# An early split of x, the heads' norms inside the attention, the gated norm spread over the gates, and constant products in the pauses

**Trace summary.** How to read it: one execution, slowest core, us unless ns; L and a number is a source line. 1 busy time by engine, 2 the same in 40 slices (tenths; PEclk the granted TensorE clock), 3 DMA queues, 4 the chain that set the end, 5 groups by cost and what they waited for, 6 DMA issues and landing times.

```text
span 2000.1 us, 30495 instructions
## 1 busy us (share of the span) xinstructions
PE 1878.6 (94%) x12663; PEld 1431.8 (72%) x12663; DVE 1082.9 (54%) x2167; ACT 741.0 (37%) x1218; POOL 50.1 (3%) x76
## 2 busy tenths in 40 slices
PE   6899969999899999899887998899999999999997
PEld 3897569999898999898777998544544544445443
DVE  1855698877887787698757566422122222212213
ACT  2434545443444444465454433222222222222212
POOL 0000000000000000000116000000000000000000
PEclk9999989999999999999988999999999999999999
DMA  7546346777676887355433555578787787878782
GB/s 291 189 146 231 140 168 231 264 258 259 239 230 211 268 268 255 114 184 163 153 101 121 164 177 218 195 299 362 290 347 309 312 337 266 358 298 354 298 328 85
DMA packets 91595, 474.15 MB, mean 237 GB/s; under 512 B 10033, under 2 KB 13233, under 8 KB 73025
## 3 DMA queue, kind: packets, MB, share of 16 engines
q1 hardware_dynamic: 87776, 464.95, 64.2%
q0 software_dynamic: 1312, 4.23, 0.7%
q10 hardware_dynamic: 2368, 3.02, 0.4%
HBM read 546.58 MB, written 1.08 MB: 274 GB/s over the span
## 4 chain that ended last, share of the span: by engine, by line
PE 85%; DVE 9%; ACT 3%; DMA 1%; issue 1%; POOL 0%; ACTq 0%; DVEq 0%; POOLq 0%
PE bank L1013 16%; PE bank L570 14%; PE bank L571 13%; PE bank L572 13%; PE bank L1036 9%; PE bank L1045 5%; PE bank L1000 4%; DVE arena L1464 3%; DVE wlo L1451 2%; PE bank L743 1%; DMA xT<-in_xT 1%; DVE arena L1455 1%; PE bank L763 1%; PE bank L776 1%; PE bank L594 1%
## 5 line engine op out<-in xcount | busy, mean ns | idle before, releaser
L570 PE MATMUL bank<-low,whi 128*128 128x256 f32 (+1 forms) x1664 | 489.2, 294 | 39.7 <-DVE wlo L1451 21.9
L572 PE MATMUL bank<-low,wlo 128*128 128x256 f32 (+1 forms) x1664 | 483.6, 291 | 0.0
L1451 DVE TENSOR_TENSOR wlo<-raw,whi 128x1024 fp32r<-128x1024 f32 x310 | 372.7, 1214 | 166.1 <-ACT whi L1084 165.7
L571 PE MATMUL bank<-low,whi 128*128 128x256 f32 x1536 | 440.5, 287 | 0.0
L1084 ACT ACTIVATE whi<-raw 128x1024 fp32r<-128x1024 f32 x310 | 320.0, 1043 | 240.5 <-PE bank L572 236.6
L570 PEld LDWEIGHTS bank<-low,whi 128*128 128x128 f32 x1664 | 326.0, 196 | 44.8 <-issue 25.6
L572 PEld LDWEIGHTS bank<-low,wlo 128*128 128x128 f32 x1664 | 325.6, 196 | 2.5
L571 PEld LDWEIGHTS bank<-low,whi 128*128 128x128 f32 x1536 | 301.3, 196 | 0.1
L1088 ACT ACTIVATE work<-bank 128x256 f32<-128x256 f32 (+1 forms) x215 | 84.9, 399 | 469.0 <-PE bank L1013 297.2
L571 PE MATMUL bank<-top,whi 128*128 128x256 f32 (+1 forms) x800 | 234.4, 293 | 0.0
L570 PE MATMUL bank<-top,whi 128*128 128x256 f32 x672 | 194.4, 289 | 12.6 <-DVE top L1455 12.6
(11 more groups left out here) (289 smaller groups left out, 2692.1 us busy)
## 6 DMA issues: line engine op xcount, KB each, us to landing
raw<-in_tiles SPq DMA_DIRECT2D x302, 512.0 KB, 4.2
arena<-in_exp_in SPq DMA_DIRECT2D x48, 2048.0 KB
raw<-in_raw_tiles SPq DMA_DIRECT2D x98, 512.0 KB, 4.4
arena<-in_exp_down SPq DMA_DIRECT2D x48, 1024.0 KB
raw<-in_exp_in SPq DMA_DIRECT2D x24, 2048.0 KB, 7.9
split_f<-in_exp_in SPq DMA_DIRECT2D x24, 2048.0 KB
raw<-in_exp_down SPq DMA_DIRECT2D x24, 1024.0 KB, 8.0
nsq<-in_exp_down SPq DMA_DIRECT2D x24, 1024.0 KB
```

The source lines that it names most:

```text
L570: e.matmul(o, ah, bh, start=first, stop=False)
L571: e.matmul(o, ah, bl, start=False, stop=False)
L572: return e.matmul(o, al, bh, start=False, stop=last)
L1451: e.tensor_tensor(lo, w_raw(n), hi.bitcast(F32), ALU.subtract).then_inc(*mark("s_wlo", ("lo", n)))
```

**Timings so far.**

- median of 3 runs: 2007.54 us (2002.66 to 2010.35)
- profiled execution, its time: 2001.95 us
- profiled execution, its span: 2000.1 us
- TensorE matmul busy: 1878.6 us (94%), 12663 instructions
- VectorE busy: 1082.9 us (54%)
- ScalarE busy: 741.0 us (37%)
- GpSimd busy: 50.1 us (3%)
- mean granted TensorE clock: 0.975

**Task.**

```python
# both networks: shift, scale and gate of every norm come from a condition vector
mod = silu(c) @ ada_w[i] + ada_b[i]
h = rmsnorm(x, norm1_g[i]) * (1 + sc1) + sh1
hc = rmsnorm(ctx, norm1_g[i]) * (1 + csc1) + csh1
q from h; k, v from concat(hc, h)               # h @ wqkv, 1,024 x 3,072
p = softmax(s[..., 0]) - lam * softmax(s[..., 1])
o = p @ v                                        # 8 heads of 128
y = (rmsnorm(o, subln_g) * (1 - lam_init)) @ wo  # a norm for each head
x = x + g1 * y
x = x + g2 * swiglu(modulate(rmsnorm(x, norm2_g[i]), sh2, sc2))
...
z, xbc, dt_raw, xp, gts = split(u @ w_in)
y = ssd(silu(conv(xbc)), dt) + D_skip * xs
y = rmsnorm(y * silu(z)) over 8 groups of 256    # the gated norm
mixed = (sigmoid(g_ssd) * (y @ w_br_ssd) + sigmoid(g_pool) * (pool(xp) @ w_br_pool)) @ w_out
...
shared = (silu(u @ ws_gate) * (u @ ws_up)) @ ws_down
h = h + g2 * (routed experts + shared)
```

**Modification.**

- At the start, x is loaded ahead of the constants, with x and ctx laid out by the host so that a partition's eight chunks are contiguous. The squares of x are summed over the chunks on VectorE, those of ctx on GpSimd, and one product each replaces eight. The scale and shift of two chunks are applied, and the two chunks split, as soon as their part of the modulation vector is there. The first weight tile is loaded ahead of the last four tiles of the modulation. The norm of ctx moves into the `q` stage.
- In the attention, a head's square, its product with the constant matrix and its root are made within the loop; the last two heads follow behind the loop, and the `da_wo` products begin with the first chunks. The first four `da_wo` tiles are split ahead of the attention.
- The gated norm's sums over partitions follow the third and fourth block of `xp`, and its refinement and split are spread over the blocks of `gt`.
- The state space's cumulative sum and its transposition move in between the `xbc` blocks.
- At the shared expert, the second factor, the low parts and the last two weight splits move from VectorE to ScalarE and GpSimd.
- `warm(n)` issues n constant products of 128x128 by 128x512 float32, whose result nobody reads: 35 in all, at the start and at the norms between the stages.

The diff, cut to its core:

```diff
                 load_early(r)
             place = {x: i for i, x in enumerate(LABELS)}
-            frees = [(place["w", max(0, m - NRAW - AHEAD)], 0, m) for m in range(len(WT))]
+            frees = [(place["w", max(0, m - NRAW - AHEAD)], 0, m) for m in range(1, len(WT))]
             frees += [(place["att", max(0, r - 8) // 2] if r >= 4 else place["w", STAGE["k"][0]], 2, r) for r in range(2 * N_UNIT)]
             frees += [(place[RAW_AT[max(0, r - NASIS)]] if r >= NASIS else -1, 1, r) for r in range(len(RAW))]
             for _, ring, n in sorted(frees):
...
                 e.memset(unit_row[i], 0.0).then_inc(*mark("s_pool", ("rows 0", i)))
+            w.wait_ge(*at("sq", "c"))
+            for n in (4, 2, 1):
+                if n < 4:
+                    w.wait_ge(*at("csq", 2 * n))
+                e.tensor_tensor(csq[:, 0:n, :], csq[:, 0:n, :], csq[:, n:2 * n, :], ALU.add).then_inc(*mark("s_pool", ("csq", n)))
...
+            w.wait_ge(*at("free", "e_in", 0))
+            w.wait_ge(*at("free", "e_in", 1))
+            e.tensor_tensor(gate_tmp[0], up_e, gate_tmp[0], ALU.mult).then_inc(*mark("s_pool", ("hidf",)))
+            m = STAGE["e_out"][0]
+            w.wait_ge(*at("hi", m))
+            e.tensor_tensor(w_split(m)[1], w_raw(m), w_split(m)[0].bitcast(F32), ALU.subtract).then_inc(*mark("s_pool", ("lo", m)))
+            w.wait_ge(*at("hidEhi"))
+            e.tensor_tensor(hidE.lo, three(gate_tmp[0], 2), hidE.hi.bitcast(F32), ALU.subtract).then_inc(*mark("s_pool", ("hidE",)))
+            m = STAGE["e_out"][1]
+            w.wait_ge(*at("hi", m))
+            e.tensor_tensor(w_split(m)[1], w_raw(m), w_split(m)[0].bitcast(F32), ALU.subtract).then_inc(*mark("s_pool", ("lo", m)))
...
+
+            warmed = [0]
+
+            def warm(n):
+
+                o = take(w, "warm", warmed[0])
+                for i in range(n):
+                    ins = e.matmul(o[:, :], ident, const[:, 2 * P:2 * P + 512], start=True, stop=True)
+                ins.then_inc(*mark("s_matmul", ("free", "warm", warmed[0])))
+                warmed[0] += 1
...
-            def mean_all(tag, src, ones, key):
+            def mean_all(tag, src, key):
+
+                w.wait_ge(*at("ones", 1.0 / P))
                 w.wait_ge(*at(*key))
-                o = take(w, "ms", tag)
-                for k in range(KD):
-                    ins = e.matmul(o[:, 0:T], ones[:, :], src[:, k, :], start=k == 0, stop=k == KD - 1)
-                ins.then_inc(*mark("s_matmul", ("full", "ms", tag)))
+                e.matmul(take(w, "ms", tag)[:, 0:T], ones_d[:, :], src, start=True, stop=True).then_inc(
+                    *mark("s_matmul", ("full", "ms", tag)))
...
                 for k in range(4):
+                    if between and k == 2:
+                        between()
                     for n in range(4):
                         ins = one(ts[n // 2 * 2], n, k)
...
                 if mean:
                     for k in range(4, KD):
+                        if k == 6:
+                            warm(1)
                         mean_part(mean, k)
...
-            w.wait_ge(*at("const"))
-            w.wait_ge(*at("ones", 1.0 / P))
             for b in range(8):
                 early(b)
                 if b:
                     early_turn(b - 1)
                 if b == 2:
-                    mean_all("x", nsq, ones_d, ("sq", "x"))
-                if b == 5:
-                    mean_all("c", nsq, ones_d, ("sq", "c"))
+                    mean_all("x", xsum, ("xsum",))
+            warm(2)
             early_turn(7)
-
-
-            project("q", hcat.part(256, 512), KD, lambda k: ("h", "x", k // 2 * 2))
+            warm(3)
+
+
+            project("q", hcat.part(256, 512), KD, lambda k: ("h", "x", k // 2 * 2), b=1)
+            mean_all("c", csq[:, 0, :], ("csq", 1))
+            project("q", hcat.part(256, 512), KD, lambda k: ("h", "x", k // 2 * 2), a=1)
...
+            def head_mean(hd):
+                w.wait_ge(*at("osq", hd))
+                e.matmul(take(w, "om", hd)[:, 0:T], ones_h[:, :], osq[:, hd, :], start=True, stop=True).then_inc(
+                    *mark("s_matmul", ("full", "om", hd)))
+
...
+                if 5 <= u <= 17 and u % 2:
+                    head_mean((u - 5) // 2)
...
-            for hd in range(8):
-                w.wait_ge(*at("osq", hd // 2 * 2))
-                e.matmul(take(w, "om", hd)[:, 0:T], ones_h[:, :], osq[:, hd, :], start=True, stop=True).then_inc(
-                    *mark("s_matmul", ("full", "om", hd)))
-            project("da_wo", on, KD, lambda k: ("on", k // 2 * 2), mean="n2a")
+            need = lambda k: ("on", k)
+            project_first("da_wo", on, need, between=lambda: head_mean(7))
+            project("da_wo", on, KD, need, mean="n2a", a=2)
...
             def ffn(layer, tag, mean):
                 hk = lambda k: ("h", tag, k)
+                warm(4)
                 project_first(("in", layer), h, hk)
...
             hb = lambda k: ("h", "n1b", k)
+            warm(4)
             project_first("sc_c", h, hb)
...
             hc = lambda k: ("h", "n1c", k)
+            warm(7)
             project_first("xbc", h, hc)
...
-            project("xbc", h, KD, hc, a=2)
+            project("xbc", h, KD, hc, a=2, b=9)
+
             w.wait_ge(*at("a"))
             o = take(w, "cs")
             for c in range(2):
                 ins = e.matmul(o[:, c * 32:c * 32 + 32], triu, a_[:, c * 32:c * 32 + 32], start=True, stop=True)
             ins.then_inc(*mark("s_matmul", ("full", "cs")))
+            project("xbc", h, KD, hc, a=9, b=10)
             w.wait_ge(*at("free", "cs"))
             o = take(w, "csT")
             e.transpose(o[0:64, 0:P], cs_, ident).then_inc(*mark("s_matmul", ("full", "csT")))
+            project("xbc", h, KD, hc, a=10)
             for c in range(2):
...
-                if q == 1:
-                    for g in range(8):
+                if q >= 2:
+                    for g in range(4 * q - 8, 4 * q - 4):
...
+            warm(6)
...
             e.dma_start(small[:, :], I["small"]).then_inc(*mark("s_small", ("small",), by=16))
+            e.dma_start(xT[:, :, :], three(I["xT"], KD)).then_inc(*mark("s_x", ("xT",), by=16))
             e.dma_start(const[:, :], I["const"]).then_inc(*mark("s_const", ("const",), by=16))
-            e.dma_start(xT[:, :, :], I["xT"].rearrange("(k p) t -> p k t", p=P)).then_inc(*mark("s_x", ("xT",), by=16))
-            e.dma_start(ctxT, I["ctxT"].rearrange("(k p) t -> p k t", p=P)).then_inc(*mark("s_ctx", ("ctxT",), by=16))
+            e.dma_start(ctxT, three(I["ctxT"], KD)).then_inc(*mark("s_ctx", ("ctxT",), by=16))
...
-            for b in range(3):
-                early_rows(b)
+            def x_high(k):
+                w.wait_ge(*at("na2", "x", k + 1))
+                act(hcat.part(256, 512).hi[:, k:k + 2, :], nsq[:, k:k + 2, :], ACT.Copy, ("hhi", "x", k))
+
...
+            act(csq, ctxT, ACT.Square, ("sq", "c"))
+            for b in (5, 6, 7):
                 early_rows(b)
-            norm_split("x", hcat.part(256, 512))
+                x_high(2 * b - 10)
+                if b == 6:
+                    hi_to(0)
+            x_high(6)
...
+            def head_roots(a, b):
+                w.wait_ge(*at("free", "om", b - 1))
+                act(ors[:, a:b, :], osq[:, a:b, :], ACT.Abs_reciprocal_sqrt, ("oy0", a))
+
+            def head_root(hd):
+                w.wait_ge(*at("full", "om", hd))
+                w.wait_ge(*at("eps"))
+                act(ors[:, hd, :], bank("om", hd)[:, 0:T], ACT.Abs_reciprocal_sqrt, ("oy0", hd), bias=vec("eps"))
+
+            def heads_high(a, b):
+                w.wait_ge(*at("of", a))
+                act(on.hi[:, a:b, :], ors[:, a:b, :], ACT.Copy, ("onhi", a))
+
+            hi_to(STAGE["da_wo"][3])
...
+                    act(osq[:, hd, :], bank("pv", hd)[:, 0:T], ACT.Square, ("free", "pv", hd), ("osq", hd))
                 if u < N_UNIT:
...
+                if u == 13:
+                    head_roots(0, 4)
+                if u == 15:
+                    heads_high(0, 2)
+                if u == 16:
+                    heads_high(2, 4)
+                    head_roots(4, 6)
+            head_root(6)
+            heads_high(4, 6)
+            head_root(7)
+            heads_high(6, 7)
+            heads_high(7, 8)
...
             act(q_, w_, ACT.Ln, ("dt ln",))
             act(vec("A"), sm("a_log"), ACT.Exp, ("A exp",))
-            stage("xbc", 2, xbc_out, a=2)
-            xbc_silu(15)
+            stage("xbc", 2, xbc_out, a=2, b=9)
             w.wait_ge(*at("full", "cs"))
             act(cs_, bank("cs")[:, 0:64], ACT.Copy, ("free", "cs"))
+            stage("xbc", 2, xbc_out, a=9, b=10)
             w.wait_ge(*at("full", "csT"))
             act(csT, bank("csT")[0:64, 0:P], ACT.Copy, ("free", "csT"), ("csT",))
+            stage("xbc", 2, xbc_out, a=10)
+            xbc_silu(15)
             for q in range(2):
...
```

(185 more changed lines are left out.)

53 lines of the change are left out of this document (18 added, 35 removed).

**Predicted.** The prediction took TensorE, busy for 94% of the span, to bound the kernel. Start 13, heads' norms 13, gated norm 14, constant products 8 and cumulative sum with router 7 summed to 55 us: 1953 us, range 1938 to 1977.

**Outcome.** New time over old: 0.9868, so faster.

| | before | after |
|---|---|---|
| median | 2008.02 us (2002.66 to 2010.35, 4 runs) | 1980.35 us (1979.94 to 1981.18, 4 runs) |
| ratio to before, 95% interval | | 0.9868 (0.9855 to 0.988) |
| profiled execution, its time | 2001.95 us | 1980.49 us |
| profiled execution, its span | 2000.1 us | 1978.7 us |

The kernel is 27.7 us faster, half of the 55 us that were forecast.

A forecast was written before the change was run, and what follows sets the result against it.

The forecast's parts named there:

- the second term: Behind the attention: TensorE's 12.6 us wait goes, as six of eight heads are normed inside the loop; with the clock 13 us.
- The gated norm: At the gated norm: spreading it over the gates, where VectorE has room, removes TensorE's idle time and low clock; 14 us.
- The constant products: At the norms between stages: pauses stay, but constant products hold TensorE's clock; 8 us over five pauses.
- The start: Ahead of the first q product: the 10.6 us wait goes nearly whole; with shorter sums of squares and the clock 13 us.
- the fifth term: In xbc and at the router: the cumulative sum moved inside xbc and a lighter VectorE at the router win 7 us.
- The named way to a slower kernel: 35 constant products delay ready products, 30 us, while VectorE gives back the moves' gains: near 2037 us; slower by over 0.5%: 0.02.

**Why half of the gain came: the heads' norms paid nothing.**

The forecast was 55 us in five terms; 27.7 came. The step that failed is the second term, 13 us for norming the attention's heads inside the loop instead of behind it. It was worth nothing: with the heads' norms put back behind the attention, and all else as changed, the kernel took 1979.2 us against 1980.35. This is the main cause of the shortfall, 13 of the 27 us that are missing.

The argument was that TensorE waited 12.6 us behind the attention for these norms, that six of eight heads could be normed inside, and that the heads' sums "only move". The wait did go: from the product of the seventh of eight heads with the values to the first da_wo product (da_wo is the attention's output projection) the changed kernel takes 8.5 us instead of 22.7. But the forecast took the wait for the gain and put nothing down for what the moved work does at its new place. Between the attention's first score and the first feed-forward product three things used up the 14.2 us, and 3.9 more.

- In the loop, 9.9 us. Each head's sum takes one more bank out of seven that go round, and VectorE copied the sum out last in its turn. TensorE met the same bank seven takes later, still full, and a head took 11.33 us instead of 9.35. The trace put most of these waits down to ScalarE's square; with VectorE's copy moved to the front of its turn, and nothing else, the kernel took 1971.2 us, the waits vanished and a head took 9.78. So the waits are the largest single loss: 7.4 us by the traces, 9.1 by the two times and 7.2 when each is held against the kernel before that ran beside it. The other 2.5 are the sums themselves, which take 0.44 us of TensorE each.
- Behind the loop, 4.5 us. There VectorE, not TensorE, sets the end. It works off eight modulation halves (multiply-adds that build the later layers' scales and shifts) during the da_wo products besides the splits and sums, and was busy nearly without a gap both before and after. Starting the products 6.9 us earlier (260.19 instead of 267.07) made the first feed-forward product only 2.4 us earlier. With the halves moved to the k products the stage took 31.7 us instead of 38.4, and the kernel 1973.3. The trace of the kernel before had it: VectorE was busy for 3.7 to 4.0 of every 4 us from 252 to 296 us, but only TensorE's wait was taken into the forecast. Three of these stretches, with the length and then the busy time of TensorE, its weight loads, VectorE, ScalarE and GpSimd, the granted clock, the DMA share and GB/s:

```profile
256.00:260.00 4.00, 0.00 (x0) 0.00 (x0) 3.83 (x7) 0.63 (x1) 0.00 (x0) 0.64 0.00 0
276.00:280.00 4.00, 4.00 (x36) 4.00 (x35) 3.77 (x9) 1.67 (x2) 0.00 (x0) 1.00 0.87 282
288.00:292.00 4.00, 4.00 (x33) 3.92 (x32) 3.66 (x8) 2.00 (x4) 0.00 (x0) 1.00 0.84 313
```

- At the loop's head, 3.7 us. The first da_wo tiles are now split ahead of the attention, and VectorE's first maximum of the scores starts 3.97 us after the first score instead of 1.88; TensorE waits 2.59 us, and over the next 10 us or so its granted clock is 0.83. This stayed when the heads' norms were put back. It is read from the traces; no run undoes it alone.

The late copy and the halves were not undone together, so whether the 13 us come then is open.

The other terms:

- The gated norm, 14 us forecast, carries most of the gain: put back, it cost 9.1 us in the runs and 10.5 in the spans. The mechanism was right, and in its own stretch, from the state space loop to the pooling, the trace has 13.4 us. The term left out that the pooling behind the gates then waits for VectorE, 1.0 and 0.5 us; 2.0 us go between the pooling and the shared expert. What is still missing from 14 is about what two executions differ by.
- The constant products, 8 us forecast: without them the kernel took 1988.99 us, 8.6 more. They kept the granted clock at 1.00 where it fell to 0.83 without them, from 500 to 520 us, behind the second layer's first norm. That the size came out is in part luck: by the traces 6.2 us came from three of the five norms, some 2 us each where 1.7 had been estimated, and nothing from the other two, while 2.7 came at the start, where the forecast had counted the clock to another term.
- The start, 13 us forecast: put back, it cost 8.5 us, with the 2.7 of its five constant products. The first q product came 11.5 us earlier, but the first k product only 6.4, since ctx's norm moved into the q stage, where VectorE has the weights' low parts and the rotations to make; TensorE waits there five times, 4.8 us in all, for a low part.
- The cumulative sum inside xbc and the lighter VectorE at the router, 7 us forecast, were not tried alone. By first products they give 1.3 us (xbc to the state space loop; 1.1 to 3.8 in the traces of the experiments) and 3.2 us (shared expert to the gather). The experts behind them take 1.6 us more than before.

The three terms that hold, 9.1, 8.6 and 8.5 us by undoing each, add up to 26.2; less the 2.7 that the last two share it is 23.5 of the 27.7 that were measured. The remaining 4.2 are near the 4.5 that the fifth term shows; each sum is good to some 2 us, and terms undone one at a time need not add up. The named way to a slower kernel, constant products in front of products that were ready, was seen at two places and is small: 0.3 us behind the attention, where VectorE was late, and 1.3 at the router's norm.

**What to carry to other kernels.**

A wait of TensorE is worth what its end would become without it, so look at the engine that it waits for: if that is busy without a gap until the stage's end, moving one piece of its work only shifts the wait. When a product is added to a loop whose banks go round, count the takes and find who empties the new bank and where in that engine's turn; a copy at the end of a turn can hold up a product that has nothing to do with it. Where two engines end almost together, here 0.05 us apart, the releaser that a trace names can be the wrong one, and one moved instruction tells. Work that is moved ahead of a loop stands in front of the loop's first turn: look at what that turn waits for.

**What the runs showed of the hardware.**

Constant products did not hold the clock everywhere. Where TensorE had stood still for 0.46 us ahead of the norm's last products, four ran at full clock in 3.60 us; behind the attention, after 2.97 us of standing still, the granted clock was 0.66 in that stretch and four took 4.71.

The same pause did not always cost the clock. At the head of the attention loop TensorE waits 2.59 us in the changed kernel as in the one with VectorE's copy moved; from 170 to 180 us the granted clock was 0.83 in the first and 1.00 in the second, and the first head's product with the values came 1.7 us sooner behind the first score. In the five other traces with this wait the clock was 0.83 from 5 to 15 us behind the first score, so the second is the exception.

Mixing the exponential and the reciprocal root on ScalarE inside the loop brought table loads: three of 1.28 us between 240 and 256 us in the changed kernel, where the kernel before has one. The Trainium skill gives about 1283 ns for the load in "ScalarE: Activation LUTs", under "What ACT_TABLE_LOAD costs"; the trace agrees. What they cost the loop was not tried.

The bracket of a wait understated it: 1.31 us were shown, and 1.55 went from a head's period when the wait was removed. A likely reason, not shown here, is that the ends of the products ahead of it are modelled in the profile.
